# Moving four modulation chunks from TensorE to VectorE, with the sums and the router's vectors rearranged around them

**Trace summary.** How to read it: one execution, slowest core, us unless ns; L and a number is a source line. 1 busy time by engine, 2 the same in 40 slices (tenths; PEclk the granted TensorE clock), 3 DMA queues, 4 the chain that set the end, 5 groups by cost and what they waited for, 6 DMA issues and landing times.

```text
span 1519.1 us, 18514 instructions
## 1 busy us (share of the span) xinstructions
PE 1450.2 (95%) x7830; PEld 882.7 (58%) x7830; DVE 610.9 (40%) x1027; ACT 254.7 (17%) x358; POOL 26.7 (2%) x58
## 2 busy tenths in 40 slices
PE   6999999999999999999989999999999899899998
PEld 3667799888889997445435335335335335335433
DVE  4454977877768986101301301301301301211313
ACT  4233223333324232000000000000000000000200
POOL 0000000000000000000000000000000000000000
PEclk8999999999999999999999999999999999999999
DMA  9999698777787659999999999999999999999999
GB/s 374 403 395 370 250 335 312 283 259 261 250 320 261 223 184 381 390 437 429 428 437 427 431 431 432 432 431 432 432 432 431 433 431 431 433 429 431 432 420 340
DMA packets 99839, 572.48 MB, mean 377 GB/s; under 512 B 9596, under 2 KB 54596, under 8 KB 76740
## 3 DMA queue, kind: packets, MB, share of 16 engines
q1 hardware_dynamic: 88400, 520.14, 84.0%
q0 software_dynamic: 6912, 50.33, 8.6%
q10 hardware_dynamic: 4468, 1.14, 0.3%
HBM read 565.02 MB, written 6.55 MB: 376 GB/s over the span
## 4 chain that ended last, share of the span: by engine, by line
PE 74%; DMA 22%; SPq 2%; DVE 1%; issue 1%; ACT 0%; DVEq 0%
PE psum L645 72%; DMA ring<-in_w_up 19%; DMA ring<-in_w_ada 2%; SPq L555 2%; DMA ring<-in_w_down 1%; PE psum L655 0%; PE psum L844 0%; PE psum L1096 0%; PE psum L1066 0%; SPq L445 0%; PE psum L807 0%; DVE hid L1912 0%; PE psum L678 0%; SPq L463 0%; DVE hid L1911 0%
## 5 line engine op out<-in xcount | busy, mean ns | idle before, releaser
L645 PE MATMUL psum<-ring,hid 128*64 128x512 f32 x3024 | 685.8, 601 | 47.4 <-DMA ring<-in_w_up 34.1
L645 PEld LDWEIGHTS psum<-ring,hid 128*64 128x64 f32 x3024 | 243.2, 139 | 466.5 <-issue 415.7
L1982 DVE TENSOR_TENSOR hid<-psum,hid 128x512 f32<-128x512 f32 x16 | 11.1, 692 | 516.2 <-PE psum L645 516.2
L645 PE MATMUL psum<-h_parts,w_parts 128*128 128x384 f32 x1152 | 207.0, 337 | 0.0
L645 PEld LDWEIGHTS psum<-h_parts,w_parts 128*128 128x128 f32 x1152 | 199.9, 188 | 3.5 <-issue 2.5
L1529 DVE TENSOR_TENSOR w_parts<-ring,w_parts 128x2048 fp32r<-128x2048 f32 x52 | 119.0, 2289 | 66.2 <-ACT w_parts L1229 66.0
L1229 ACT ACTIVATE w_parts<-ring 128x2048 fp32r<-128x2048 f32 x52 | 99.6, 1915 | 207.2 <-PE psum L645 176.2
L645 PE MATMUL psum<-w_parts,h_parts 128*128 128x512 f32 x432 | 103.3, 395 | 0.6 <-DVE h_parts L1573 0.6
L645 PE MATMUL psum<-ring,early 128*32 128x512 f32 (+5 forms) x678 | 96.5, 547 | 6.5 <-DMA ring<-in_w_ada 5.5
L645 PEld LDWEIGHTS psum<-w_parts,h_parts 128*128 128x128 f32 x432 | 79.7, 188 | 25.6 <-issue 9.2
L645 PEld LDWEIGHTS psum<-early,mix 128*128 128x128 f32 x768 | 86.6, 192 | 9.0 <-issue 9.0
(11 more groups left out here) (221 smaller groups left out, 757.6 us busy)
## 6 DMA issues: line engine op xcount, KB each, us to landing
ring<-in_w_up SPq DMA_DIRECT2D x30, 4096.0 KB, 23.1
ring<-in_w_gate SPq DMA_DIRECT2D x28, 4096.0 KB, 29.3
ring<-in_w_down SPq DMA_DIRECT2D x26, 4096.0 KB, 29.5
ring<-in_w_ada POOLq DMA_DIRECT2D x48, 1024.0 KB, 7.4
ring<-in_w_in SPq DMA_DIRECT2D x36, 1024.0 KB, 8.0
ring<-in_w_ada SPq DMA_DIRECT2D x28, 768.0 KB, 15.5
res<-in_w_ada SPq DMA_DIRECT2D x16, 1024.0 KB, 5.2
ring<-in_w_out SPq DMA_DIRECT2D x16, 1024.0 KB, 5.6
```

What stands on the lines that cost most here:

```text
L645: return nc.tensor.matmul(out, lhsT, rhs, start=start, stop=stop, skip_group_check=True)
L1982: tt(by_row, bank[1][:, :].rearrange("p (b a) -> p a b", a=4), by_row, ALU.mult).then_inc(act_ready, 1)
```

**Starting point.**

| what | value |
|---|---|
| median of three runs | 1520.74 us (1520.53 to 1525.64) |
| profiled execution, its own time | 1520.83 us |
| span of the profile | 1519.1 us |
| busy: TensorE, VectorE, ScalarE | 1450.2, 610.9, 254.7 us (95%, 40%, 17%) |
| TensorE busy in each 20 us stretch from 400 to 580 us | 20.00 us |
| VectorE busy from 400 to 420, 420 to 440, 440 to 460 us | 15.81, 12.15, 15.08 us |
| VectorE busy from 480 to 500, 500 to 520, 520 to 540 us | 18.73, 18.01, 19.15 us |
| one output unit on TensorE (48 matmuls, timeline) | 8.48 us |
| moved by the DMA from 600 to 620 us | 361 GB/s |
| granted TensorE clock of the execution | 0.987 |

**Reference program.**

```python
def ada_modulation(cond, w_ada, b_ada):
    m = jax.nn.silu(cond) @ w_ada + b_ada          # w_ada: 2048 x (6 * 2048)
    return [p[:, None, :] for p in jnp.split(m, N_MOD, axis=-1)]

def trunk_layer(x, cond, ...):
    sh1, sc1, g1, sh2, sc2, g2 = ada_modulation(cond, w_ada, b_ada)
    h = rms_norm(x, g_norm1) * (1 + sc1) + sh1
    proj = h @ w_in                                # q, k, v, and three conv blocks
    ...                                            # attention and short convolution
    mixed = jnp.concatenate([rms_norm(attn, g_attn_out), rms_norm(conv_out, g_conv_out)], axis=-1)
    x = x + g1 * (mixed @ w_out)
    h2 = rms_norm(x, g_norm2) * (1 + sc2) + sh2
    x = x + g2 * ec_moe(h2, w_router, w_gate, w_up, w_down)   # 16 experts, each takes its top tokens
    return x, k, v
```

**Patch.** The chunks 0 to 3 of modulation 5 leave TensorE: VectorE now adds up all 16 (`HERE = 0`). Chunks 0 to 2 are done in steps 20 to 22 of the convolution stage, into a stretch of the tile of x (`early_up`), and the addition of chunk 3 in output step 2 moves the sums to the place that they had before. Chunk 4 to 15 follow in output steps 3 to 14. The third modulation's additions stand in earlier steps (the last in 18 instead of 19), and its partition sums after unit 19 instead of 21. x comes back in two transfers, a third of it as before, the rest after `early_up` has been read. The router's vectors are prepared in output step 10 instead of 6, beside two additions.

```diff
--- before.py
+++ after.py
@@ -59,20 +59,24 @@
 
 
 STREAM = [2, 4, 5]
-HERE = 4
-EVENT_SETS = [[(m, k) for k in range(first, min(first + 2, KC + 1))] for m in STREAM for first in range(0, KC + 1 if m < N_MOD - 1 else HERE, 2)]
+HERE = 0
+EVENT_SETS = [[(m, k) for k in range(first, min(first + 2, KC + 1 if m < N_MOD - 1 else HERE))]
+              for m in STREAM for first in range(0, KC + 1 if m < N_MOD - 1 else HERE, 2)]
 SETS_Q = [(14, 2)]
 SETS_KV = [(1, 3), (3, 2)]
-SETS_CONV = {s: 3 + n for n, s in enumerate([0, 1, 3, 4, 6, 7, 9, 10, 12, 13, 15, 16, 17, 18, 19, 21, 23])}
+SETS_CONV = {s: 3 + n for n, s in enumerate([0, 1, 3, 4, 6, 7, 9, 10, 12, 13, 15, 16, 17, 18, 19])}
 
 
 ORDER = [2, 4, 3, 5]
-CONV_ADDS = [1, 2, 3, 4, 5, 7, 8, 9, 10, 11, 13, 14, 15, 16, 17, 19]
-CONV_SUMS = 21
+CONV_ADDS = [0, 1, 2, 3, 5, 7, 8, 9, 10, 12, 13, 14, 15, 16, 17, 18]
+CONV_SUMS = 19
 X_PARTS = 6
 X_PART = KC * T // X_PARTS
 ADDED = range(HERE, KC)
-ADDS_AT = {s: 2 for s in (3, 4, 5, 7, 8, 9, 10, 11, 12, 13)} | {2: 1, 14: 3}
+EARLY_ADDS = {20: 2, 21: 2, 22: 2}
+EARLY = 6
+X_EARLY, X_LATE_AT = 2, 30
+ADDS_AT = {s: 2 for s in (2, 4, 5, 6, 7, 8, 9, 10, 11, 12, 13)} | {3: 1, 14: 3}
 ADA_USES = 2 * KC + HERE + 1
 
 
@@ -249,6 +253,7 @@
         ada_buf = [ring[:, 7, 0:D], ring[:, 7, D:2 * D]]
         added_up = [ring[:, 6, 0:D], ring[:, 6, D:2 * D]]
         added_up_3 = [res[:, 0:D], res[:, D:2 * D]]
+        early_up = [res[:, D:2 * D], res[:, 2 * D:3 * D]]
         chunk_3 = res[:, 2 * D:3 * D]
         x_copy = nc.dram_tensor("x_copy", (X_PARTS, P, X_PART), F32).ap()
 
@@ -519,12 +524,15 @@
                     first_load(FIRST_AT[s])
                 if s - 4 in CONV_ADDS[:-1]:
                     chunk_load(CONV_ADDS.index(s - 4) + 1)
-                if s - 4 == 19:
+                if s - 4 == 18:
                     perm_move(4)
                 if s - 4 == CONV_SUMS + 1:
                     sp.wait_ge(summed_3, 1)
-                    sp.dma_start(res[:, :].rearrange("p (n t) -> p n t", n=X_PARTS), x_copy.rearrange("n p t -> p n t")).then_inc(x_back, 16)
+                    sp.dma_start(res[:, 0:X_EARLY * X_PART].rearrange("p (n t) -> p n t", n=X_EARLY), x_copy[0:X_EARLY].rearrange("n p t -> p n t")).then_inc(x_back, 16)
                     perm_move(3)
+                if s == X_LATE_AT:
+                    sp.wait_ge(add_done, EARLY + 2)
+                    sp.dma_start(res[:, X_EARLY * X_PART:].rearrange("p (n t) -> p n t", t=X_PART), x_copy[X_EARLY:].rearrange("n p t -> p n t")).then_inc(x_back, 16)
 
 
 
@@ -986,7 +994,8 @@
             last.then_inc(aff_turned, 1)
             turn_groups(range(5, 12), rows_src, rows_banks, rows_turned, rows_free)
             pe.wait_ge(add_done, 2 * len(ADDED))
-            partition_sums(bank[0], added_up, False, ada_free)
+            pe.wait_ge(mod_read, 2)
+            partition_sums(bank[0], added_up, True, ada_free)
             pe.wait_ge(rows_out, 8)
             pe.wait_ge(rank_ready, 1)
             for h in range(2):
@@ -1655,6 +1664,28 @@
                         v.wait_ge(add_done_3, 2 * k + n - 1)
                         stt(added_up_3[n], chunk_3, cond[:, k, n:n + 1], added_up_3[n], ALU.mult, ALU.add).then_inc(add_done_3, 1)
 
+            adds = [0]
+
+            def ada_add(count):
+                for i in range(adds[0], adds[0] + count):
+                    k, n = ADDED[i // 2], i % 2
+                    t = 2 * KC + k
+                    rows, sums = ada_buf[t % 2], added_up[n]
+                    v.wait_ge(ada_landed[t % 2], 16 * (t // 2 + 1))
+                    if i < 2:
+                        ts(early_up[n], rows, cond[:, k, n:n + 1], None, ALU.mult).then_inc(add_done, 1)
+                    elif i < EARLY:
+                        v.wait_ge(add_done, i - 1)
+                        stt(early_up[n], rows, cond[:, k, n:n + 1], early_up[n], ALU.mult, ALU.add).then_inc(add_done, 1)
+                    elif i < EARLY + 2:
+                        v.wait_ge(unit_used, U_QKV + U_CONV)
+                        v.wait_ge(add_done, i - 1)
+                        stt(sums, rows, cond[:, k, n:n + 1], early_up[n], ALU.mult, ALU.add).then_inc(add_done, 1)
+                    else:
+                        v.wait_ge(add_done, i - 1)
+                        stt(sums, rows, cond[:, k, n:n + 1], sums, ALU.mult, ALU.add).then_inc(add_done, 1)
+                adds[0] += count
+
             for n in range(U_QKV - U_Q):
                 lo_part(U_Q + n + 1)
                 prep(n)
@@ -1784,6 +1815,7 @@
                         mix_lo(k)
                 if s in CONV_ADDS:
                     chunk_add(CONV_ADDS.index(s))
+                ada_add(EARLY_ADDS.get(s, 0))
             lo_part(U_QKV + U_CONV + 1)
             v.wait_ge(sums_done, 3)
             invert_root(ssum[1], bank[4][:, 0:T], D_CONV)
@@ -1801,6 +1833,8 @@
             v.wait_ge(x_back, 16)
 
             def x1_chunk(c):
+                if (c + 1) * T > X_EARLY * X_PART:
+                    v.wait_ge(x_back, 32)
                 if c % 2 == 0:
                     v.wait_ge(out_acc, c // 2 + 1)
                 else:
@@ -1837,21 +1871,6 @@
                 copy(shift_sum[:, 2, :], shift_sum[:, 1, :]).then_inc(router_ready, 1)
 
 
-            adds = [0]
-
-            def ada_add(count):
-                for i in range(adds[0], adds[0] + count):
-                    k, n = ADDED[i // 2], i % 2
-                    t = 2 * KC + k
-                    v.wait_ge(ada_landed[t % 2], 16 * (t // 2 + 1))
-                    if i < 2:
-                        v.wait_ge(unit_used, U_QKV + U_CONV)
-                        ts(added_up[n], ada_buf[t % 2], cond[:, k, n:n + 1], None, ALU.mult).then_inc(add_done, 1)
-                    else:
-                        v.wait_ge(add_done, i - 1)
-                        stt(added_up[n], ada_buf[t % 2], cond[:, k, n:n + 1], added_up[n], ALU.mult, ALU.add).then_inc(add_done, 1)
-                adds[0] += count
-
             for s in range(1, U_OUT + 1):
                 if s == U_OUT:
                     sq2_add(KC - 2)
@@ -1866,7 +1885,7 @@
                 for c in DRAINED[s - 1]:
                     if c < KC - 2:
                         sq2_add(c)
-                if s == 6:
+                if s == 10:
                     router()
                 ada_add(ADDS_AT.get(s, 0))
 
```

**After the run.** Run time stayed within half a per cent, up by 0.21%.

| | before | changed |
|---|---|---|
| median of 22 runs each | 1522.01 us | 1525.50 us |
| lowest and highest | 1518.96 to 1525.75 us | 1523.78 to 1527.44 us |
| profiled execution, its own time | 1520.83 us | 1524.18 us |
| span of the profile | 1519.1 us | 1522.5 us |

The ratio of the times is 1.0021, with a 95% interval from 1.0015 to 1.0028: 0.2% slower, and clear of the noise. The times of the kernel before spread over 7 us and lie in two groups of eleven, up to 1521.06 us and from 1522.96 us, so that the median stands in the gap between them. Those of the changed kernel spread over 4 us, and the lowest of them lies above 15 of the 22 before. The last experiment bears on why.

A forecast was written before the change was run, and what follows sets the result against it. TensorE's instruction stream was taken to bound the stage ahead of the experts. 3.5 us off less about 1.5 us given back made 2 us net: 1518.7 us, range 1515.0 to 1522.5.

The forecast's parts named there:

- 3.5 us of TensorE's work removed: Ahead of the experts: four chunks of the last modulation leave TensorE's stream, two holding it 1.74 us; 3.5 us off.
- 1.5 us given back: VectorE's added work: about 1 us of waiting around units 22 to 24 and some 0.5 us in the output stage.
- only move to an earlier unit: Third modulation's closing partition sums: they stay on TensorE and just come at an earlier unit; no cost was put on this.
- some 1 us around units 22 to 24: Convolution steps 20 to 22: VectorE's added pairs overrun, double buffering hides most, leaving an estimated 1 us of waiting.
- an odd chunk's bank for 0.5 us: Output step 10: router's vectors beside a pair of adds overrun by 2.8 us and can delay a bank release some 0.5 us.
- The carry to the end: Ahead of the experts: whatever leaves TensorE's stream brings the experts' start, and so the end, forward; 2 us net.

The follow-up runs named there:

- The last experiment: Loads of the third modulation's chunks 1 to 4 cut to 128 of 2048 columns, in both kernels: changed kernel 1521.33 us, kernel before 1519.91 us.

**Why the prediction was wrong.**

The prediction had 1518.7 us with a range up to 1522.5, a gain of 2 us from 3.5 us of TensorE's work removed and 1.5 us given back. The kernel took 1525.50 us, 0.2% slower (ratio 1.0021, 1.0015 to 1.0028). Within 0.5% was right, but that holds for any change of under 7.6 us; the direction and the range were not right.

**The step that failed: the third modulation's move was counted as free.** VectorE adds up the third modulation chunk by chunk in a table of steps, and the change shifts that table forward. The prediction said that its partition sums "only move to an earlier unit", and did not look at the other end of that move, where the first additions go from steps 1 to 5 into steps 0, 1, 2, 3 and 5. That is the main cause of the outcome. In step 1 VectorE now stands 3.23 us before chunk 1, whose load could be issued only after chunk 0's additions, since both use one buffer; behind it in VectorE's stream is the copy that TensorE's unit 2 needs for its second product, and TensorE waited 3.02 us for it. From unit 1 to unit 19 TensorE lost 3.30 us in the profiled execution. With only the first additions put back the kernel took 1523.46 us, 2.0 us less; with only those additions moved in the kernel before it took 1525.16 us, beside 1523.28 us without (ratio 1.0012, 1.0003 to 1.0022); and with the loads of chunks 1 to 4 cut to a sixteenth, and additions of the same 4.62 us, the wait fell to 0.21 us and the time by 4.2 us, to 1521.33 us. The cause is the landing of the chunk and not the length of VectorE's additions, which with the small loads still cost unit 2 some 0.5 us. The 2.0 and 4.2 us are differences from the 1525.50 us of other rounds.

**The removed work was sized rightly, but not all of it was to be had.** The four chunks of modulation 5 were put at 3.5 us. With VectorE's additions that replace them (steps 20 to 22) cut to 128 of their 2048 columns, TensorE went from unit 19 to the output stage in 45.39 us against 49.08 before: 3.69 us. Right behind it TensorE's weight loads wait 1.05 us for operands that VectorE makes there: with the first additions put back and VectorE's added work made narrow, 0.8 us was still lost between the first output unit and the router (109.74 against 108.92 us).

**What VectorE gives back was named rightly and put too low.** The prediction put 1.5 us on it; in the profiled execution TensorE gave back 0.98 us ahead of the output stage and 3.37 us in it, 4.35 us in all, and that is more than the whole gain. The additions in steps 20 to 22 were said to cost some 1 us around units 22 to 24. They delayed a weight split (0.82 us of waiting), a part of the attention's operand (0.31 us) and a sum (0.76 us) at the first output unit; TensorE's start there came 0.98 us later than with narrow additions (46.37 to 45.39 us), and by the second matmul group of that unit it was 2.49 us late (454.00 to 451.51 us) instead of 0.88. The router's vectors beside a pair of additions were said to hold an odd chunk's bank for 0.5 us: it was 0.87 us of waiting, two units later, in unit 12, and TensorE's delay grew there from 3.08 to 4.25 us; with the pair of additions beside the router's vectors cut to 128 columns the wait was gone. So this term was mis-sized by nearly 3 us, which is almost as much as the wait at unit 2 cost, and without that wait the change would still not have paid: with the chunk's landing out of the way in both kernels the changed one is still 1.4 us slower (1521.33 to 1519.91 us).

**The time before was itself not one number.** The prediction took 1520.74 us, the median of three, one of which was 1525.64. With whole loads the runs of the kernel before lie in two groups, up to about 1521 and above 1522 us; with small loads all lie between 1519.43 and 1521.30. In the upper group, by all that the runs show, chunk 4 lands too late for its additions in step 5; no such execution of that kernel was profiled. The changed schedule has no addition in step 4, so it gives up this wait, but takes the one in step 1, which was in every profile with the new first steps and whole loads (3.02, 2.72 and 2.20 us). Over medians, with those of the small loads from other rounds: 1519.9 us without either wait, 2.1 us more for the kernel before; 1.4 us and then 4.2 us more for the changed one.

**The carry to the end held.** That what TensorE loses or gains ahead of the experts reaches the end was assumed. TensorE was 4.32 us later at the experts' first gather and the span 3.4 us longer. Over the profiled executions of the seven other kernels TensorE came to the gather 0.2 to 5.0 us later than in the kernel before, and each execution's own time followed that within 1.3 us. With the first additions put back and the additions of steps 20 to 22 and of output step 10 made narrow, the kernel was 2.1 us faster than the one before (ratio 0.9986, 0.9977 to 0.9995). Why the experts' stage kept only 3.4 of the 4.3 us in the first pair of executions is open.

**What to carry to other kernels.**

When a schedule table is shifted, look at both of its ends: an addition that was moved forward may stand behind a single-buffered load that cannot be issued any sooner, and in an engine that works in order the wait then falls on whatever comes next in that stream. An engine that is 40% busy over the span can have no room at all in the steps that matter; count its idle time between two things that another engine waits for, not its share. Work that is taken off the busiest engine may be a gain only as far as the engine that feeds it next is ready sooner too. And when a few runs of the kernel before differ by more than the effect that is forecast, look for a wait that comes and goes before taking their median as the base.

**What the runs showed of the hardware.**

A wait of TensorE can cost more than its length, and not in every execution. After 2.72 us at unit 2, in the kernel before with the moved first additions, the granted clock fell to 0.50 from 207 to 209 us, 1.2 GHz instead of 2.4, and 24 matmuls took 5.90 us instead of 4.43; after 2.13 us at unit 6 it was 0.50 from 250 to 252 us, and they took 6.02 us. After 3.02 us in the changed kernel's profiled execution, at the same place as the first, it stayed at 1.00 and they took 4.46 us. The columns are the stretch, then the busy times of TensorE, its weight loads, VectorE, ScalarE and GpSimd, the granted clock, and the DMA; first the kernel before with the moved additions, then the changed kernel:

```profile
207.00:209.00 2.00, 1.98 (x6) 1.98 (x7) 2.00 (x1) 0.00 (x0) 0.00 (x0) 0.50 1.02 410
```

```profile
207.30:209.00 1.70, 1.68 (x9) 1.68 (x10) 1.70 (x1) 0.00 (x0) 0.00 (x0) 1.00 1.06 417
```

The Trainium skill ("TensorE: Matmul & The Clock Gate", Part 1) gives these two levels for the gated clock, 1.2 and 2.4 GHz, and the rows agree, with 0.50 or 1.00. It also says that the number of slow matmuls at a kernel's start differs from run to run; here the difference stands in the middle of the kernel, behind waits of 2.72 and 3.02 us.

The landing of one and the same 1 MB load moved by more than the room that the schedule had. The load of the third modulation's chunk 3 landed 5.8 us after its issue in the profile of the kernel before and 8.5 us after it in that of the changed kernel with the first additions put back, and VectorE's additions began right then, 5.9 us (219.53 to 225.42 us) and 8.6 us (221.43 to 230.05 us) after the issue, in the same step; the next chunk's load is issued behind it, and so the delay came to TensorE in one of the two and not in the other.
